# Two transformer blocks in one kernel: the opening in a new order, score products in pairs, norms merged at two boundaries

**Profiler page.** One profiled execution on the slowest core, in us unless ns is written; L12 is line 12 of the kernel. 1 busy time (PEld: TensorE's weight loads), 2 busy tenths in 40 slices (PEclk: granted clock), 3 DMA queues, 4 the chain that ended last, 5 costly groups with the idle time before them and its releaser, 6 DMA issues.

```text
span 748.2 us, 9221 instructions
## 1 busy us (share of the span) xinstructions
PE 707.7 (95%) x3543; PEld 579.9 (78%) x3543; DVE 522.2 (70%) x799; ACT 366.6 (49%) x606; POOL 58.7 (8%) x97
## 2 busy tenths in 40 slices
PE   3899999999999999999999969999989999999996
PEld 3787886777777878888888858798767888887885
DVE  5764666756587877878576676956888677764744
ACT  4654555556435453444545446554544556543531
POOL 2442000300000100000000030000100000000000
PEclk9999999999999999999999999999999999999999
DMA  9968632332337687965868675663635555548451
GB/s 312 315 196 284 208 113 100 114 112 59 112 113 280 213 309 272 329 243 181 278 229 280 241 205 210 195 251 102 230 115 173 174 202 187 169 149 302 154 183 57
DMA packets 78716, 148.72 MB, mean 199 GB/s; under 512 B 3284, under 2 KB 13824, under 8 KB 78544
## 3 DMA queue, kind: packets, MB, share of 16 engines
q1 hardware_dynamic: 76464, 142.85, 55.3%
q0 software_dynamic: 1776, 4.58, 2.1%
q10 hardware_dynamic: 432, 0.70, 0.3%
HBM read 147.07 MB, written 1.05 MB: 198 GB/s over the span
## 4 chain that ended last, share of the span: by engine, by line
PE 76%; DVE 11%; DMA 4%; ACT 4%; issue 3%; POOL 2%; SPq 0%; ACTq 0%; DVEq 0%; POOLq 0%
PE bank L478 18%; PE bank L480 17%; PE bank L479 17%; PE bank L506 7%; DVE weights_low L1733 5%; PE bank L508 4%; PE bank L530 3%; ACT weights_high L1116 3%; PE bank L692 1%; DMA raw_weights<-in_w_in 1%; DMA raw_weights<-in_w_gate 1%; PE bank L727 1%; PE bank L797 1%; DMA raw_weights<-in_w_ff 1%; DVE ada_acc L2041 1%
## 5 line engine op out<-in xcount | busy, mean ns | idle before, releaser
L1733 DVE TENSOR_TENSOR weights_low<-raw_weights,weights_high 128x1024 fp32r<-128x1024 f32 (+4 forms) x222 | 257.9, 1178 | 136.4 <-ACT weights_high L1116 134.5
L1116 ACT ACTIVATE weights_high<-raw_weights 128x1024 fp32r<-128x1024 f32 (+4 forms) x222 | 224.2, 1021 | 168.3 <-PE bank L480 119.6
L478 PE MATMUL bank<-weights_high,uT 128*128 128x512 f32 (+4 forms) x560 | 222.0, 396 | 11.9 <-DVE weights_low L1733 7.2
L480 PE MATMUL bank<-weights_low,uT 128*128 128x512 f32 (+4 forms) x560 | 211.8, 378 | 0.0
L479 PE MATMUL bank<-weights_high,uT 128*128 128x512 f32 (+4 forms) x560 | 211.2, 377 | 0.0
L478 PEld LDWEIGHTS bank<-weights_high,uT 128*128 128x128 f32 x560 | 106.3, 190 | 35.2 <-DVE weights_low L1733 10.5
L480 PEld LDWEIGHTS bank<-weights_low,uT 128*128 128x128 f32 x560 | 106.0, 189 | 19.5
L479 PEld LDWEIGHTS bank<-weights_high,uT 128*128 128x128 f32 x560 | 106.4, 190 | 17.2 <-issue 1.7
L478 PE MATMUL bank<-weights_high,hidden_high 128*128 128x512 f32 x216 | 86.0, 398 | 0.4 <-DVE weights_low L1733 0.4
L480 PE MATMUL bank<-weights_low,hidden_high 128*128 128x512 f32 x216 | 84.1, 390 | 0.0
L479 PE MATMUL bank<-weights_high,hidden_low 128*128 128x512 f32 x216 | 84.1, 389 | 0.0
(11 more groups left out here) (264 smaller groups left out, 631.1 us busy)
## 6 DMA issues: line engine op xcount, KB each, us to landing
raw_weights<-in_w_ff SPq DMA_DIRECT2D x32, 1024.0 KB, 5.4
raw_weights<-in_w_in SPq DMA_DIRECT2D x24, 1024.0 KB, 6.6
raw_weights<-in_w_ada SPq DMA_DIRECT2D x24, 1024.0 KB, 7.4
raw_weights<-in_w_gate SPq DMA_DIRECT2D x10, 1024.0 KB, 5.5
raw_weights<-in_w_up SPq DMA_DIRECT2D x10, 1024.0 KB, 5.9
raw_weights<-in_w_down SPq DMA_DIRECT2D x10, 1024.0 KB, 5.3
raw_weights<-in_w_out SPq DMA_DIRECT2D x8, 1024.0 KB, 5.0
raw_weights<-in_w_in SPq DMA_DIRECT2D x4, 528.0 KB, 6.0
```

Of the source, the lines that this page charges most:

```text
L478: te.matmul(dst, xh, wh, start=u["opens"] and j == 0, stop=False)
L480: last = te.matmul(dst, xh, wl, start=False, stop=u["closes"] and j == u["kn"] - 1)
L1116: sc.activation(high[:, at, 0:u["kn"] * u["n"]].rearrange("p (k n) -> p k n", k=u["kn"]), W.view(u["slab"])[:, u["at"]:u["at"] + u["kn"], ...
L1733: v.tensor_tensor(l, W.view(u["slab"])[:, u["at"]:u["at"] + u["kn"], :], h.bitcast(F32), ALU.subtract).then_inc(unit_low, 1)
```

**Old kernel.**

| | us |
|---|---|
| median of 3 runs (lowest, highest) | 749.53 (747.41, 750.31) |
| the profiled execution, its span | 749.51, 748.20 |
| PE busy | 707.7 |
| DVE, ACT, POOL busy | 522.2, 366.6, 58.7 |

**Task.**

```python
u = rms_norm(x, attn_norm_g)            # x * rsqrt(mean(x*x) + eps) * gain
(dq, dk, dv, nq, kc_, vc_, ks_, vs_, kw_, vw_, ngate, mgate) = split(u @ w_in)
...                                     # rope on dq, dk, nq, kc_, ks_, kw_
y_a = differential_attention(dq, dk, dv, lam)        # 4 heads
k_cmp, v_cmp = compress(kc_), compress(vc_)
o_c, o_s, o_w = nsa_attention(nq, k_cmp, v_cmp, ks_, vs_, kw_, vw_)   # 8 heads, 2 kv groups
h = x + (mg0 * (y_a @ w_branch_a) + mg1 * (y_b @ w_branch_b)) @ w_out
h = h + swiglu(rms_norm(h, ffn_norm_g))
h = rms_norm(h, final_norm_g)
# second block: norm, shift and scale from c @ w_ada, mLSTM and pooling mixer, feed-forward
h = h + gate * mixer2(modulate(rms_norm(h, g_mix), shift, scale))
h = h + gate * ffn2(modulate(rms_norm(h, g_ffn), shift, scale))
```

**Modification.**

- **Opening.** The gain comes as 8 rows of 128, first in SP's queue; PE turns it into columns. x is turned raw as it lands (L536 in the new numbering), and DVE multiplies by the gain column as it reads the bank (L1816). Ten products of ones on PE stand ahead of it. The second tile's first half is turned ahead of the first product. `kva` goes by groups of two units. Angles, ropes of kva and squares stand behind the splits that follow; the turn of the compress sources goes from `dq` to `kvb`; POOL's transfers go behind its ropes, the positions to ACT's queue.
- **Pairs.** Items of the nsa kind alternate between the kv groups, and the scores of both (rows 0 to 63 and 64 to 127) are issued one behind the other into banks 6 and 7, then both masks.
- **First feed-forward.** One more unit runs ahead of the turn of the second tile.
- **Two boundaries.** The product with the scale row is made before the norm is known; behind the norm one operation for each half is left. The second tile's residual goes ahead of the first tile's split, and ACT's last high part goes behind its splits and squares (`walk_less_one`).

```diff
-            W.split(name, w_in, c0, n)
+            W.split(name, w_in, c0, n, by=2 if name == "kva" else SPLIT_UNITS)
...
-                [("nsa", h, q) for h in range(NSA_H) for q in range(NT)]
+                [("nsa", g * HPG + j, q) for j in range(HPG) for q in range(NT) for g in range(G)]
...
+            for i in range(N_WARM):
+                te.matmul(aux_banks[0].ap[:, 0:P], ones[:, :], ones[:, :], start=True, stop=True)
...
+            turn("gain", [gain_rows[:, :]], "aux")
             for h in range(2):
-                pe.wait_ge(x_gained, 2)
-                turn_rows(("x", 0, h), xn, 0, h)
+                pe.wait_ge(x_landed[0], 16)
+                turn_rows(("x", 0, h), x, 0, h)
...
             chunk = products("kva", uT_h, uT_l, u_inputs, pairs[0])
-            advance(chunk, 2)
-            pe.wait_ge(x_gained, 4)
-            turn_rows(("x", 1, 0), xn, 1, 0)
-            advance(chunk, 1)
-            turn_rows(("x", 1, 1), xn, 1, 1)
+            pe.wait_ge(x_landed[1], 16)
+            turn_rows(("x", 1, 0), x, 1, 0)
+            advance(chunk, 1)
+            turn_rows(("x", 1, 1), x, 1, 1)
...
+            def nsa_scores(first):
...
+                opened = [(n, open_scores(n)) for n in (first, first + 1)]
+                for n, s in opened:
                     kind, h, q = ITEMS[n]
                     rows = slice((h // HPG) * DH, (h // HPG + 1) * DH)
-                    te.matmul(s, nqT[rows, h % HPG, tile(q)], kswT[rows, :, 0:width],
+                    te.matmul(s, nqT[rows, h % HPG, tile(q)], kswT[rows, :, 0:(q + 1) * P],
                               start=True, stop=False, skip_group_check=True)
...
+                for n, s in opened:
+                    mask_scores(n, s)
...
                 advance(chunk, 1)
                 if i == 0:
+                    advance(chunk, 1)
                     turn_ffn(1, 0)
...
-            sc.dma_start(row_a[:, :], io["attn_norm_g"].to_broadcast([P, D])).then_inc(attn_gain_landed, 16)
...
-            gained(0)
+            full("gain")
+            v.tensor_copy(gain_cols[:, :], fills["gain"].ap[:, 0:KD]).then_inc(fills["gain"].emptied, 1)
+            taken("gain")
+            gained(0, 0)
+            gained(0, 1)
+            x_low_part(0, 0)
+            lows(2)
...
+            chunk = walk("kva", lows)
+            advance(chunk, 4)
...
-            chunk = walk("kva", lows)
-            advance(chunk, 4)
-            rope_kva(0)
-            finish(chunk)
-            rope_kva(1)
+            for t in range(NT):
+                rope_kva(t)
...
+            def both_gained(t, h):
...
+                v.tensor_tensor(y, y, row_b[:, half(h)], ALU.mult).then_inc(both_gains, 1)
...
+                both_gained(t, 1)
                 dve.wait_ge(inverse_rms, n_variances[0])
                 own(v.tensor_tensor(q[:, 0:1], r[:, 0:1], r[:, 1:2], ALU.mult))
...
-                    own(v.scalar_tensor_tensor(y, y, q[:, 0:1], row_b[:, half(h)], ALU.mult, ALU.mult))
-                    v.tensor_tensor(y, y, row_c[:, half(h)], ALU.add).then_inc(mix2_in, 1)
+                    v.scalar_tensor_tensor(y, y, q[:, 0:1], row_c[:, half(h)], ALU.mult, ALU.add).then_inc(mix2_in, 1)
...
-            for h in range(2):
-                split_u(("mix2", 0, h), 0, 4 * h)
+            down_added(1, 1)
+            split_u(("mix2", 0, 0), 0, 0)
             lows()
-            down_added(1, 1)
+            split_u(("mix2", 0, 1), 0, 4)
             lows(2)
...
+                v.tensor_tensor(xn[:, t, half(h)], x[:, t, half(h)], row_f[:, half(h)], ALU.mult).then_inc(ffn2_gained, 1)
...
-                    own(v.scalar_tensor_tensor(y, x[:, t, half(h)], rms_out2[t], row_f[:, half(h)], ALU.mult, ALU.mult))
-                    v.tensor_tensor(y, y, row_e[:, half(h)], ALU.add).then_inc(ffn2_in, 1)
+                    v.scalar_tensor_tensor(y, y, rms_out2[t], row_e[:, half(h)], ALU.mult, ALU.add).then_inc(ffn2_in, 1)
...
+            sy.dma_start(gain_rows[:, :], io["attn_norm_g"].rearrange("a (k p) -> (a k) p", p=P)).then_inc(attn_gain_landed, 16)
+            sy.dma_start(cst[:, 0:P], consts[:, 0:P]).then_inc(ident_landed, 16)
             sy.dma_start(x[:, 0, :], x_in[0, tile(0), :]).then_inc(x_landed[0], 16)
-            sy.dma_start(cst[:, 0:P], consts[:, 0:P]).then_inc(ident_landed, 16)
             load_slab(0)
```

More of the change, by code:

```diff
@@ L563, in tensor_program @@
             turn("vectors", [vec_rows[:, :]])
+            finish(chunk)
+            chunk = products("kvb", uT_h, uT_l, u_inputs, pairs[0])
             advance(chunk, 1)
@@ L1121, in full, with walk_less_one @@
                 act.wait_ge(fills[key].full, fills[key].filled)
+            def walk_less_one(name, each):
+                units = W.chunks[name]
+                for group in W.groups(name):
+                    for t in range(NT):
+                        for u in group:
+                            if t == NT - 1 and u is not units[-1]:
+                                each()
+                            yield
             def split_high(key, dst_h):
@@ L1193, in scalar_program @@
             sc.activation(small[:, 8:8 + KD], vec_cols[:, V_C:V_C + KD], ACT.Exp, scale=-1.0).then_inc(exp_small, 1)
-            advance(chunk, 1)
-            full("sources")
-            src = fills["sources"].ap[:, :].rearrange("p (v t) -> p v t", v=2)
-            for g in range(G):
-                last = sc.activation(x2T[0:DH, g, :, :], src[g * DH:(g + 1) * DH, :, :], ACT.Copy)
-            last.then_inc(sources_half, 1)
             finish(chunk)
@@ L1213, in scalar_program @@
             advance(chunk, 1)
+            full("sources")
+            src = fills["sources"].ap[:, :].rearrange("p (v t) -> p v t", v=2)
+            for g in range(G):
+                last = sc.activation(x2T[0:DH, g, :, :], src[g * DH:(g + 1) * DH, :, :], ACT.Copy)
+            last.then_inc(sources_half, 1)
+            advance(chunk, 1)
             empty_heads("dq", 0)
-            advance(chunk, 3)
+            advance(chunk, 2)
             empty_kvb(0)
@@ L1782, in vector_program @@
             own(v.tensor_scalar(turns[:, :, :, :], turns[:, :, :, :], MAGIC, None, ALU.subtract))
-            for h in range(2):
-                split_u(("x", 0, h), 0, 4 * h)
-            lows(4)
-            gained(1)
             for part in TWO_PI_PARTS:
@@ L1794, in vector_program @@
                 variance(x_sums[t], rms_x[t])
-            for h in range(2):
-                split_u(("x", 1, h), 1, 4 * h)
             dve.wait_ge(rotations, 1)
@@ L1847, in vector_program @@
             rope(("dq", 0), 0, BANK, fills["dq", 0].emptied, "ks")
-            advance(chunk, 1)
-            dve.wait_ge(sources_half, 1)
-            src = fills["sources"].ap[:, :].rearrange("p (v t) -> p v t", v=2)
-            for g in range(G):
-                last = v.tensor_copy(x2T[DH:P, g, :, 0:T - 1], src[g * DH:(g + 1) * DH, :, 1:T])
-            last.then_inc(fills["sources"].emptied, 1)
             finish(chunk)
@@ L1862, in vector_program @@
             chunk = walk("kvb", lows)
-            advance(chunk, 4)
+            advance(chunk, 1)
+            dve.wait_ge(sources_half, 1)
+            src = fills["sources"].ap[:, :].rearrange("p (v t) -> p v t", v=2)
+            for g in range(G):
+                last = v.tensor_copy(x2T[DH:P, g, :, 0:T - 1], src[g * DH:(g + 1) * DH, :, 1:T])
+            last.then_inc(fills["sources"].emptied, 1)
+            advance(chunk, 3)
             rope(("kvb", 0), KV, KV, rope_made, "dq")
@@ L2199, in vector_program @@
             four_rows(chunk, 7, 0)
+            for t in range(NT):
+                both_gained(t, 0)
             advance(chunk, 4)
```

182 lines of the change are left out of this document (107 added, 75 removed).

**Estimate beforehand.** TensorE, busy 95% of the span, was taken to bound the kernel, so gains come from filling its holes or shortening its work. Terms 2.5 + 6.0 + 0.7 + 2.2 + 1.1 = 12.5 us gave 737.0; range 732 to 743.

**Effect.** New time over old: 0.9872, so faster.

| | before | changed |
|---|---|---|
| median, us (lowest to highest), 6 runs each | 749.28 (747.41 to 751.35) | 740.20 (737.48 to 740.65) |
| ratio, 95% interval | | 0.9872 (0.9853 to 0.9890) |
| profiled execution, its span | 749.51, 748.20 | 740.65, 739.3 |

The change gains 1.28%, 9.6 us (8.2 to 11.0). Forecast were 12.5 us and 737.0, with a range of 732 to 743: the time lies inside it, 3.2 us above the forecast. The two traces, laid side by side at the same products, say where it came from: the opening gives nothing (the product behind `kvb` starts at 49.51 in place of 49.70, but the first scores of the sparse attention at 121.53 in place of 121.24), the sparse attention 3.9 us, the first feed-forward 1.0, the second mixer's norm 2.7, the last feed-forward's norm and what follows it 1.9; together, less the 0.3 us that are lost ahead of the first scores, 9.2.

What follows compares the result with a forecast made beforehand.

Steps and rivals of the forecast that it cites:

- Rival 1: Sparse-attention score pairs overlap by one pass only, gaining 2.7 us instead of 6.0: 740.3 us; chance 0.20.
- rival 4: The norms gain nothing, as other waits (low parts) take their place: 740.3 us; chance 0.08.
- Part 1, the opening: Opening up to kvb: earlier first product and fewer TensorE waits, 2.5 us gained, ends 0.5 and 5.0.
- this low part's end at 36.6: Opening: VectorE's first low part of kvb ends at 36.6 us, so kvb starts there instead of at 39.3.
- the chain later: Opening's low end, 0.5 us gained: VectorE's chain later by two 0.69 us rope products, plus a clock dip.
- The 0.7 us that I took for the clock in the first projection: Opening: warm-up products raise TensorE's clock; half of the 1.4 us saving on ten matmuls was taken.
- Part 2, the pairs: Sparse-attention score products run side by side in pairs: 7.5 us less work, 6.0 gained, ends 0.8 and 7.5.
- the allowance for waits, 1.5: Sparse attention: 1.5 us taken off the pairs' 7.5 for new waits, about half a microsecond at two or three boundaries.
- Rival 3: Pairs wait for both banks, 3.0 us at each of seven boundaries, 21 in all: 756.5 us, slower; chance 0.03.
- Parts 3 to 5: First feed-forward 0.7 us, norm ahead of second mixer 2.2, norm ahead of last feed-forward 1.1, by smaller TensorE waits.
- The slow clock that "perhaps" went: Second mixer: 3.4 us at clock 0.50, with work of 1.7 at full clock, perhaps shrinks with the 2.69 us wait.
- Rival 2: The opening gives its gain back: VectorE's chain or the half clock takes 2 us, 739 us; chance 0.12.

Runs made afterwards that it cites:

- the filled holes: The changed kernel with eight products of ones put into each hole ahead of the second mixer's and the last feed-forward's first product: 740.14 us, ratio 0.9860.
- the run of the pairs alone: The kernel before with only the pairs of sparse-attention scores from the change: 743.87 us, ratio 0.9942.
- the opening alone: The kernel before with only the opening's part of the change: 746.73 us against 748.10 on its chip, ratio 0.9975.
- the kernel with the squares later: The changed kernel with GpSimd's diff_qT fill early and ScalarE's first two high parts of dq ahead of its squares: 735.47 us, again 736.13.

**Why the prediction was right, and where it was off.**

**The frame held.** Filling holes and shortening TensorE's work were the two ways, and the pairs and the norms gained by them. The sum was too large by 3 us: in the traces the opening and the pairs fell 4.9 us short of their terms, and the norms gave 1.6 more than theirs. So it is in part luck that the time came out as near as it did: one error hid a third of the other. It stands at 740.2, where the prediction had priced rivals 1 and 4 (740.3), and neither of them is what happened.

**Part 1, the opening** (2.5 forecast; nothing in the traces, and 1.9 when timed alone, which the trace of that run does not place in the opening). The steps up to the second projection hold roughly: first product 12.15 (11.5 forecast; x's second tile landed later, TensorE's turn of it waited till 11.34), `dq` at 23.29 (22.2), a wait for its third low part of 0.7 (0.9). The step that failed is "this low part's end at 36.6": it ended at 38.64, 2.0 us later, and TensorE started at 38.78. I had named "the chain later" as the low end, with two rope products as its cause. The cause of the larger part was GpSimd: its fill of diff_qT stands behind the powers, and the powers behind the variances, which the change moves behind the splits. I had listed GpSimd's transfers, not its fill. Before, the fill ran at 20.4 to 22.2 us, beside an operation that reads a bank, and cost nothing; now it met operations that it holds up. The experiment with the fill moved shows it, at 1.4 of the 2.0 us. The rest lay further up: with the two high parts of `dq` made earlier as well, the low part ends at 36.30 and `kvb` starts at 36.44, and the opening gains the 2.5 us that were forecast.

The 0.7 us that I took for the clock in the first projection did not come either: its matmuls are slow till 17.0 us, where they were till 15.8. It would have been worth nothing, as VectorE's chain decides. (A matmul there takes 0.32 us at the lower level and 0.17 at the higher one, by the distance of their starts; the 0.306 and 0.164 of the prediction divide by counts that hold a matmul cut by the edge of the stretch, and turns. The 1.4 us hardly change.) The half microsecond of clock for the new wait was not lost in this trace, where `kvb` runs at clock 1.00; in four other runs with the same wait of 3.0 us it ran at 0.50 for a while, and from its start to the product behind it took 1.1 to 2.3 us longer.

**Part 2, the pairs** (6.0 forecast; 3.9 in the traces, 4.3 alone). The mechanism was right: side by side, 7.5 us less of work forecast, 7.6 measured. The mis-sized term is the allowance for waits, 1.5. The waits for banks are 2.0 and lie at three of seven boundaries, near what I said; I did not see that a TensorE that is 7.6 us faster also meets waits for the probabilities (1.0 instead of nothing) and for the branch input at the end (1.5 instead of 0.7). In all the waits grew by 3.7. The sentence that "what TensorE saves reaches the end", from VectorE's 41 and ScalarE's 39 busy microseconds of 69, was the fault: busy shares say nothing of a chain in which a maximum waits behind a weight's low part. **Rival 1 fell**: the whole pair takes 0.63 us to the mask, not 0.93. The rule of the Trainium skill, "TensorE: Matmul & The Clock Gate", The mechanism (tiles of different row groups overlap, matmuls still start and end in program order), agrees with these rows in its first half; that the two passes of one product would hold up the other, as I read the second half, they deny. **Rival 3** has the right place, the wait for both banks, with 2.0 us in all, far from its 21.

**Parts 3 to 5** (0.7, 2.2, 1.1 forecast; 1.0, 2.7 and 1.9 measured in the traces). The direction and order hold. In the second mixer the turn of the second tile was forecast 2.1 us earlier; measured against the first tile's product, from 448.50 - 440.06 = 8.44 to 442.32 - 435.56 = 6.76, it is 1.7, and the start of its product, forecast 2.2 us earlier, came 2.4 earlier by the same measure (9.57 in place of 11.97 behind the first tile's). Of the 1.9 us of part 5, 1.4 came at the norm, and the rest at a wait far behind it that is shorter (1.49 us at 676.91 before, 0.90 at 667.60 now), for which there was no term. The slow clock that "perhaps" went moved ahead of the wait, which the prediction had named as a sign of being wrong, as it had the wait for banks. It was hardly a term at either place: where it lies now, the filled holes show that it costs nothing; where it lay, the run of the pairs alone has the norms of before and no slow stretch behind the turn, and goes from the turn of the second tile to its product in 3.54 us, against 3.53 before.

**Rival 2** is what happened in the opening: VectorE's chain took the gain back, by a cause that was not listed; **rival 4** fell.

**What to carry to other kernels.**

When a step moves, everything that follows it on its engine moves too: look where each of those operations, fills included, now lies against the others, not only where the step went. When a change makes the busiest engine's work shorter, list for each thing it waits for what stands in front of that on the engine that makes it; shares of busy time do not answer that. A pair made on one engine wants its followers in pairs too: the new order on VectorE and ScalarE gave back 2.3 of the 3.7 us that waits had taken. And before a difference between two traces is put down to an edit, lay their granted clocks side by side: a slow stretch that one execution has and the other has not made 1.6 us here.

**What the runs showed of the hardware that was not expected.**

A fill of 128 x 2048 float32 by GpSimd (1.80 us) stopped two VectorE operations on 128 x 64 from SBUF to SBUF until it was done: 1.75 and 1.61 us instead of 0.25. The Trainium skill, "SBUF — State Buffer", SBUF: two separate sides, says that GpSimd and some of VectorE's operations share a pair of ports, and that whichever starts first has it for its whole instruction; the rows agree, and the kernel before, in which the fill ran beside an operation on a bank that took its usual 0.69 us, fits it. Not every operation from SBUF to SBUF stops for a fill: in the kernel before, fills of 128 x 512 (0.52 us each, 38.32 to 39.83) ran beside two low parts of `kvb`, which took 1.01 and 1.00 us. But a low part did stop for GpSimd's sum of 128 x 512, till that ended: 2.09 us instead of 1.00, in the changed kernel and, at 2.08 or 2.09, in each run that is built on it.

Two float32 products of two passes each, on rows 0 to 63 and 64 to 127, take the time of one (0.63 against 0.62 us, 1.06 against 1.06).

A stretch of 3.4 us at clock 0.50 can cost nothing: removed at two places, the kernel's time stayed at 740.1. Others cost: 1.6 us ahead of the sparse attention (65.96 against 64.37 us for the same program), and in `kvb`, from its start to the product behind it, 11.9 us in the opening alone and 13.0 without the ones (6.8 us at 0.50 there) against 10.7 in the changed kernel. Which of them an execution has is not fixed by the kernel: of the two profiled executions of the kernel with the squares later one has a slow stretch at 432.4 and the other has not.
